# RMSNorm of the input: own tokens in TensorE's three pieces, the other parity streamed, its root applied at the K0 and V0 evictions

### Which function is being tuned?

```python
def rms_norm(x, g):
    xf = x.astype(jnp.float32)
    y = xf * lax.rsqrt(jnp.mean(xf * xf, axis=-1, keepdims=True) + RMS_EPS)
    return (y * g.astype(jnp.float32)).astype(x.dtype)
...
h = rms_norm(x, norm_mix)
z = h @ w_in              # q, k, v of three head groups, pooling inputs u, two gates
...                       # dilated window attention, pooling, gates, w_out
x = x + swiglu(rms_norm(x, norm_ffn))
y = rms_norm(x, norm_final)
```

### What does the change do?

Own tokens are normed piece by piece (384, 384, 260 columns), the pieces of the matmuls. x comes in 24 chunks of four K tiles by one piece into 11 buffers; ScalarE squares a chunk, TensorE sums it by four fp32 matmuls with the matrix of ones into one bank a piece; behind the eighth chunk come one root, one reciprocal and 32 VectorE instructions, one for each K tile, that multiply x by gain and root into hT. The first group of each piece waits for each K tile by itself. The blocks' GpSimd multiplications by the gain and VectorE's folds are gone.

The other parity comes in 32 chunks of two K tiles by 512 tokens into three buffers, one chunk after each of the groups 9 to 40. ScalarE squares it and writes x times gain, without the root, into hO; VectorE adds the squares up, TensorE sums them once for each 512 tokens, and the reciprocal root is kept as a row (rstdO). The evictions of the K0 and V0 pieces on those columns move from ScalarE (a copy) to VectorE (a multiplication by rstdO), those of the three own pieces from VectorE to ScalarE. The pooling sums multiply hO by rstdO first, one more VectorE instruction for each K tile.

```diff
 def events(groups):
-    ev = [("n", i) for i in range(7)]
-    after = {0: [7], 1: [8], 2: [9], 3: [10, 11, 12], 4: [13], 5: [14], 6: [15], 7: [16, 17]}
-    for k, i in enumerate(range(18, NBLK + 1)):
-        after[9 + 2 * k] = [i]
+    ev = [("x", q) for q in range(8)] + [("r", 0)]
+    behind = {1: [("x", 8), ("x", 9)], 2: [("x", q) for q in (10, 11, 12)], 3: [("x", q) for q in (13, 14, 15)] + [("r", 1)],
+              4: [("x", 16), ("x", 17)], 5: [("x", q) for q in (18, 19, 20)], 6: [("x", q) for q in (21, 22, 23)] + [("r", 2)]}
+    for c in range(32):
+        behind[9 + c] = [("s", 0)] * (c == 16) + [("o", c)]
+    behind[41] = [("s", 1)]
...
 def pe():
+        def own_squares(q):
+            p = q // 8
+            n, bank = OWN[p][1], Sb[p % 2]
...
+            PEe.wait_ge(s_sq, q + 1)
+            for k in range(4):
+                ins = PEe.matmul(bank[:, 0:n], lhsT=ones_f[:, :], rhs=sqb[q % 3][:, k, 0:n], start=(q % 8 == 0 and k == 0),
+                                 stop=(q % 8 == 7 and k == 3))
+            ins.then_inc(s_nrm, 1)
...
-                    PEe.wait_ge(s_h, NBLK)
+                    PEe.wait_ge(s_oh, 32)
...
-            if g.gi < 12:
-                PEe.wait_ge(s_h, (6, 12, 17)[g.pi])
...
             for kc in range(g.nkc):
+                if g.gi in (0, 4, 8):
+                    PEe.wait_ge(s_h, 32 * g.pi + kc + 1)
...
 def act():
+        def own_squares(q):
+            n = OWN[q // 8][1]
+            A.wait_ge(s_x[q % NX], 16 * (q // NX + 1))
+            if q >= 3:
+                A.wait_ge(s_nrm, q - 2)
+            A.activation(out=sqb[q % 3][:, :, 0:n], in_=xb[q % NX][:, :, 0:n], func=AF.Square).then_inc(s_sq, 1)
...
+        def other_chunk(c):
+            p, x = c // 16, xo[c % NXO]
+            A.wait_ge(s_xo[c % NXO], 16 * (c // NXO + 1))
...
+            A.activation(out=(sqo[c % 2] if c % 16 else acco)[:, :, :], in_=x[:, :, :], func=AF.Square).then_inc(s_osq, 1)
+            for k in range(2):
+                kc = 2 * (c % 16) + k
+                ins = A.activation(out=hO[:, kc, 512 * p:512 * p + 512], in_=x[:, k, :], func=AF.Copy, scale=gmix[:, kc:kc + 1])
+            ins.then_inc(s_oh, 1)
...
 def dve():
+        def own_tokens(p):
+            c0, n = OWN[p]
+            V.wait_ge(s_rt, p + 1)
+            Vc.inc(V.reciprocal(out=rs[p][:, 0:n], in_=rs[p][:, 0:n]))
+            Vc.wait()
+            for kc in range(KC):
+                V.scalar_tensor_tensor(out=hT[:, kc, c0:c0 + n], in0=xb[(8 * p + kc // 4) % NX][:, kc % 4, 0:n],
+                                       scalar=gmix[:, kc:kc + 1], in1=rs[p][:, 0:n], op0=ALU.mult, op1=ALU.mult).then_inc(s_h, 1)
...
+            elif g.kind in ("k0", "v0") and g.pi >= 3:
...
+                TT(out=cat[:, c0 // 64:(c0 + n) // 64, 1, :], in0=ps[:, 0:n].rearrange("p (b x) -> p b x", x=64),
+                   in1=rstdO[:, c0:c0 + n].rearrange("p (b x) -> p b x", x=64), op=ALU.mult).then_inc(s_evd, 1)
...
-                    Vc.inc(TT(out=s[:, 8:8 + TP], in0=own, in1=hO[:, kc, :], op=ALU.add))
+                    Vc.inc(TT(out=sB[:, 8:8 + TP], in0=hO[:, kc, :], in1=rstdO[:, :], op=ALU.mult))
+                    Vc.wait()
+                    Vc.inc(TT(out=s[:, 8:8 + TP], in0=own, in1=sB[:, 8:8 + TP], op=ALU.add))
...
 def sp():
         def norm_load(i):
...
+            if i >= NX:
+                SP.wait_ge(s_h, 4 * (i - NX + 1))
...
+        def other_load(c):
+            if c == 0:
+                SP.wait_ge(s_h, 96)
+            elif c >= NXO:
+                SP.wait_ge(s_oh, c - NXO + 1); SP.wait_ge(s_osq, c - NXO + 1)
```

More of the change, by code:

```diff
@@ L161, in plan @@
     return groups, loads, gaps, first, order_ab
-NOWN = 17
-NBLK = 33
+NX, NXO = 11, 3
 def events(groups):
-    ev = [("n", i) for i in range(7)]
-    after = {0: [7], 1: [8], 2: [9], 3: [10, 11, 12], 4: [13], 5: [14], 6: [15], 7: [16, 17]}
-    for k, i in enumerate(range(18, NBLK + 1)):
-        after[9 + 2 * k] = [i]
+    ev = [("x", q) for q in range(8)] + [("r", 0)]
[4 more added lines that the diff above has]
+    behind[41] = [("s", 1)]
     for g in groups:
         ev.append(("g", g.gi))
-        for i in after.get(g.gi, []):
-            ev.append(("n", i))
+        ev += behind.get(g.gi, [])
     return ev
@@ L207, in dscr @@
         return nc.dram_tensor(name, list(shape), dt, kind="Internal").ap()
-    x_own = din("x_own", [16, 128, 2048]); x_smp = din("x_smp", [128, KC * NS]); x_oth = din("x_oth", [16, 128, 2048])
+    x_own = [din("x_own%d" % i, [8, 128, 4 * n]) for i, (_, n) in enumerate(OWN)]; x_oth = din("x_oth", [32, 128, 1024])
     x_row = din("x_row", [KC, 128, T])
@@ L250, in build @@
     for g in GR:
-        on_act = g.kind in ("q", "u", "gate") or (g.kind in ("k0", "v0") and g.pi >= 3)
+        on_act = g.kind in ("q", "u", "gate") or (g.kind in ("k0", "v0") and g.pi < 3)
         evA.append((evA[-1] if evA else 0) + on_act)
@@ L324, in build @@
     base = Region(SB_LO, SB_HI)
-    ident_f = base.tile([128, 128], F32); ident_b = base.tile([128, 128], BF16)
+    ident_b = base.tile([128, 128], BF16)
     ones_b = base.tile([128, 128], BF16); ones_f = base.tile([128, 128], F32)
@@ L332, in build @@
     rat = base.tile([128, 4, 8], F32)
-    u_keep = base.tile([128, 16, 12], F32)
     hT_lo = base.at
@@ L343, in build @@
     R = Region(Zs, SB_HI)
-    H0 = R.at
     hO = R.tile([128, KC, TP], BF16)
+    rstdO = R.tile([128, TP], F32)
     W2 = R.at
[L347 to L353, removed]
+    xo = [R.tile([128, 2, 512], F32) for _ in range(NXO)]
+    sqo = [R.tile([128, 2, 512], F32) for _ in range(2)]
+    acco = R.tile([128, 2, 512], F32)
+    R = Region(Zs, SB_HI)
+    xb = [R.tile([128, 4, 384], F32) for _ in range(NX)]
+    sqb = [R.tile([128, 4, 384], F32) for _ in range(3)]
+    rs = [R.tile([128, 384], F32) for _ in range(3)]
     R = Region(W2, SB_HI)
@@ L357, in build @@
     pst = R.tile([128, 4, 2, 1036], BF16)
-    t8 = R.tile([128, 8, 4], F32)
+    t8 = R.tile([128, 8], F32)
     R = Region(Zs, SB_HI)
@@ L363, in build @@
     ssum = R.tile([128, NS], F32)
+    u_keep = R.tile([128, 16, 12], F32)
     R = Region(Zs, SB_HI)
@@ L422, in build @@
     s_tab = sem("bias_tables_loaded")
-    s_x = [sem("x_block_loaded%d" % i) for i in range(10)]
-    s_sq = sem("x_squared"); s_fl = sem("squares_folded"); s_nrm = sem("square_sums_in_psum"); s_sum = sem("token_sums_ready")
-    s_rt = sem("token_roots_ready"); s_xg = sem("x_times_gain"); s_h = sem("h_block_ready")
+    s_x = [sem("x_chunk_loaded%d" % i) for i in range(NX)]; s_xo = [sem("other_x_chunk_loaded%d" % i) for i in range(NXO)]
+    s_sq = sem("x_squared"); s_nrm = sem("square_sums_in_psum"); s_rt = sem("token_roots_ready"); s_h = sem("h_tile_ready")
+    s_osq = sem("other_x_squared"); s_oad = sem("other_squares_added"); s_oh = sem("other_h_ready"); s_ro = sem("other_rstd_ready")
     s_w = [sem("weights_loaded%d" % i) for i in range(NSLOT)]
@@ L451, in build @@
     s_vc = sem("dve_steps"); s_ac = sem("act_steps")
[L454 to L461, removed]
     def n_keys(i):
@@ L490, in build @@
     tb_smp = 8 * NTB
-    CON, TAB = 5, 5
+    CON, TAB = 4, 5
     def own_src(src):
@@ L514, in pe, with other_squares @@
     def pe():
[L515 to L535, removed]
+        def own_squares(q):
+            p = q // 8
+            n, bank = OWN[p][1], Sb[p % 2]
+            if q == 16:
+                PEe.wait_ge(s_rt, 1)
+            PEe.wait_ge(s_sq, q + 1)
[3 more added lines that the diff above has]
+            ins.then_inc(s_nrm, 1)
+        def other_squares(p):
+            PEe.wait_ge(s_oad, 15 * (p + 1)); PEe.wait_ge(s_rt, 3)
+            for k in range(2):
+                ins = PEe.matmul(Sb[p][:, :], lhsT=ones_f[:, :], rhs=acco[:, k, :], start=(k == 0), stop=(k == 1))
+            ins.then_inc(s_nrm, 1)
         def group(g):
@@ L596, in scores @@
                 if h == 0:
-                    PEe.wait_ge(s_rt, NBLK)
+                    PEe.wait_ge(s_rt, 5)
             for k in (range(2) if part == 0 else range(2, len(CH[i]))):
@@ L695, in pe @@
         for kind, i in EV:
-            if kind == "n":
-                norm_block(i)
+            if kind == "x":
+                own_squares(i)
+            elif kind == "s":
+                other_squares(i)
+            if kind != "g":
                 continue
@@ new lines, in own_roots @@
+        def own_roots(p):
+            n = OWN[p][1]
+            A.wait_ge(s_nrm, 8 * p + 8)
+            A.activation(out=rs[p][:, 0:n], in_=Sb[p % 2][:, 0:n], func=AF.Sqrt, scale=1.0 / D, bias=eps_t[:, 0:1]).then_inc(s_rt, 1)
+        def other_chunk(c):
+            p, x = c // 16, xo[c % NXO]
+            A.wait_ge(s_xo[c % NXO], 16 * (c // NXO + 1))
+            if c == 0:
+                A.wait_ge(s_h, 96)
+            if c == 16:
+                A.wait_ge(s_nrm, 25)
+            elif c >= 3:
+                A.wait_ge(s_oad, (c - 2) - (c - 2) // 16)
```

(142 more changed lines are left out.)

9 lines of the change are left out of this document (2 added, 7 removed).

### Where does the old version spend its time?

The page is one execution under the profiler, slowest core; times in us unless marked ns, Lnnn a source line. Parts: engine busy times, 40 slices in busy tenths (PEclk is TensorE's granted clock), DMA queues, the critical chain, the costliest instruction groups (busy, mean ns, idle before and its releaser), DMA issues.

```text
span 7186.4 us, 112690 instructions; the slowest of 8 cores (7146.9 to 7186.4 us)
## 1 busy us (share of the span) xinstructions
PE 6840.0 (95%) x46846; PEld 4526.7 (63%) x46846; DVE 1775.8 (25%) x2962; ACT 843.9 (12%) x1354; POOL 430.8 (6%) x624
## 2 busy tenths in 40 slices
PE   5689999999999988999999999999999999999995
PEld 2455556676677655666666666666666666666663
DVE  5458820133332022211211111100111111100125
ACT  1111000133454100011100000000000000000001
POOL 2210000000000000000000000000000000000000
PEclk9889999999999999999999999999999999999997
DMA  4545678655556645566555555566655555566657
GB/s 130 117 118 151 154 184 192 153 135 117 131 118 127 128 104 116 107 155 151 132 115 115 114 113 113 120 142 140 130 115 115 113 113 113 124 139 139 131 128 172
DMA packets 201324, 938.18 MB, mean 131 GB/s; under 512 B 27552, under 2 KB 32448, under 8 KB 148480
## 3 DMA queue, kind: packets, MB, share of 16 engines
q0 software_dynamic: 86832, 482.42, 37.0%
q1 hardware_dynamic: 114000, 448.55, 19.8%
HBM read 1238.24 MB, written 263.45 MB: 209 GB/s over the span
## 4 chain that ended last, share of the span: by engine, by line
PE 89%; DMA 5%; DVE 2%; issue 2%; SPq 1%; ACT 0%; DVEq 0%; ACTq 0%
PE mb L578 87%; DMA r<-P_d 2%; DMA r<-sg_d 1%; DVE r L911 1%; DVE r L1163 1%; PE tb L612 0%; PE ob L621 0%; PE sb L603 0%; SPq L1292 0%; DMA q_d<-r 0%; ACT r L721 0%; PE sb L535 0%; DMA r<-x_oth 0%; DMA r<-kv_d 0%; DMA r<-x_own 0%
## 5 line engine op out<-in xcount | busy, mean ns | idle before, releaser
L578 PE MATMUL mb<-r,r 128*128 128x384 bf16 (+2 forms) x44608 | 6649.7, 312 | 85.9 <-DVE r L968 58.4
L578 PEld LDWEIGHTS mb<-r,r 128*128 128x128 bf16 x44608 | 4363.2, 98 | 2325.1 <-issue 139.5
L804 ACT ACTIVATE r<-r 128x384 f32<-128x384 f32 (+1 forms) x258 | 125.8, 488 | 3305.3 <-DVE r L996 3305.3
L996 DVE TENSOR_TENSOR r<-mb,r 128x384 f32<-128x384 f32 (+1 forms) x258 | 132.6, 514 | 1056.1 <-PE mb L578 1055.9
L1015 DVE TENSOR_TENSOR r<-mb,r 128x384 f32<-128x384 f32 (+1 forms) x288 | 144.9, 512 | 985.4 <-PE mb L578 977.2
L1004 DVE TENSOR_TENSOR r<-mb,r 128x384 bf16<-128x384 f32 (+1 forms) x258 | 132.6, 514 | 955.3 <-PE mb L578 955.3
L1182 POOL DMA_DIRECT2D r<-w_in x152 | 81.5, 536 | 2224.6 <-PE mb L578 2191.9
L1066 DVE SCALAR_TENSOR_TENSOR r<-r,sb 128x384 f32<-128x384 f32 (+1 forms) x224 | 111.1, 531 | 251.5 <-PE sb L603 242.7
L968 DVE TENSOR_TENSOR r<-mb,r 128x384 f32<-128x384 f32 (+1 forms) x96 | 49.1, 512 | 468.4 <-PE mb L578 398.9
L939 DVE COPY r<-mb 128x384 f32<-128x384 f32 x144 | 74.1, 514 | 348.7 <-PE mb L578 343.2
L1182 POOL DMA_DIRECT2D r<-w_down x160 | 84.5, 531 | 1206.9 <-PE mb L578 1197.5
(11 more groups left out here) (111 smaller groups left out, 1670.7 us busy)
## 6 DMA issues: line engine op xcount, KB each, us to landing
r<-w_in POOLq DMA_DIRECT2D x152, 1024.0 KB, 11.2
r<-w_gate POOLq DMA_DIRECT2D x86, 1024.0 KB, 8.9
r<-w_upf POOLq DMA_DIRECT2D x86, 1024.0 KB, 9.2
r<-w_down POOLq DMA_DIRECT2D x128, 608.0 KB, 8.9
xa_d<-r SPq DMA_DIRECT2D x96, 514.0 KB, 4.9
r<-xa_d SPq DMA_DIRECT2D x96, 514.0 KB, 11.1
ks<-ck SPq DMA_DIRECT2D x72, 512.0 KB, 4.2
vs<-cv SPq DMA_DIRECT2D x72, 512.0 KB, 4.2
```

The costliest lines, as they stand in the source:

```text
L578: ins = PEe.matmul(mb[g.gi % NMB][:, 0:g.n], lhsT=tile(kc), rhs=rhs(kc), start=(kc == 0), stop=(kc == g.nkc - 1))
L804: A.activation(out=sg_t[k % 4][:, 0:n], in_=sg_t[k % 4][:, 0:n], func=AF.Silu).then_inc(s_sl, 1)
L996: TT(out=sg_t[k % 4][:, 0:n], in0=ps[:, 0:n], in1=rstdB[:, c0:c0 + n], op=ALU.mult).then_inc(s_evd, 1)
```

### What were the times without the change?

| | before |
|---|---|
| median of 3 runs | 7184.26 us (7179.78 to 7207.07) |
| the profiled execution's own time | 7187.47 us |
| its span, slowest core | 7186.4 us (cores 7146.9 to 7186.4) |
| busy, TensorE matmul | 6840.0 us (95%) |
| busy, VectorE | 1775.8 us (25%) |
| busy, ScalarE | 843.9 us (12%) |
| busy, GpSimd | 430.8 us (6%) |
| chain that ended last | PE 89%, DMA 5%, DVE 2% |

### Faster or slower?

New time over old: 0.9868, so faster.

The kernel takes 7089.7 us median (7081.5 to 7099.8) where before took 7183.1 (7179.8 to 7207.1): ratio 0.9868, 95% interval 0.9844 to 0.9891, 93 us less. The profiled execution has a span of 7090.6 us on core 5, its slowest.

What follows compares the result with a forecast made beforehand. The prediction took the first half millisecond to be bound by latency, not an engine. K0 starting near 320 us instead of 490 gains 170, less 15 given back in the K0 stage: about 155 us, so 7032 us, range 6995 to 7080.

Steps and rivals of the forecast that it cites:

- round trips: First half millisecond: each token block's square, fold, sum, root and scale, with K0 waiting for the last; the change removes them.
- The own phase ends near 180 us.: Own tokens: squares, scalings and four q jobs at 13.9 us (56 us) were to be done near 180 us.
- The first step: Start of the own tokens: piece 0, 6.3 MB beside a weight tile, should be squared near 45 us.
- Ten jobs, 139 us, follow, and the other parity hides in them.: Between own tokens and K0: ten jobs hide the other parity's work; K0 starts near 320 us instead of 490.
- The prediction's own way to the slower side: Other parity's 32 loads don't overlap, 14.41 us each, 461 us; K0 near 640, end near 7350; slower by over 0.5% 0.03.
- VectorE sets the K0 stage's pace, 28.6 us per job; 16 jobs lose some 15 us.: K0 and V0 jobs: VectorE's added work makes 28.6 us per job against 27.76, giving back some 15 us.
- The terms as written: VectorE per K0 or V0 job: eight steps of 3.06 us, two added multiplies at 1.3, two evictions near 0.65.

### Why was the prediction right in direction and too large in size?

The kernel was forecast at 7032 us, 152 us less; it took 7090 us, 93 us less, outside the range given (6995 to 7080). On cores 0 to 3, which won 97 us, some 55 us are missing, and they split roughly so: 33 before the first K0 job, 4 more than forecast in the K0 and V0 jobs and behind them, and 19 in later stages that hold the same work.

**What made it faster.** Before the change the other parity's x came in blocks of 64 tokens into two buffers. A block was loaded, squared by ScalarE and folded by VectorE; behind the folds VectorE scaled the block before, which freed a buffer, and only then was the next block asked for. With TensorE's sums moved out of the way such a turn still took 14.25 us, where the two groups of 32 matmuls beside it need 9.3. In the ten q, k and v jobs ahead of the first K0 job TensorE stood idle for 73 of 256 us and had a granted clock of 0.83. After the change x runs through three buffers that are free again after 2.3 us of ScalarE, and loads run ahead: the ten jobs took 162 us in place of 255. That is the main cause of the measured gain, shown from both sides. The old kernel with only its sums moved by one group and the loads of 14 of its 16 blocks left out did the ten jobs in 158 us, with all of the old work on VectorE and GpSimd still in it. The new kernel with one buffer in place of three took 238 us there and 7195 us in all, as long as before. TensorE's place in order at each block's sum, which the prediction put into "round trips", is a smaller part: moved alone, it gave 24 us. The own tokens won another 46 us (236.8 to 191.2); what in the change gave them was not tried by a run.

**"The own phase ends near 180 us."** It ended at 191 us on the median of cores 0 to 3 and at 198 us on the slowest core. The first step was right: the first piece of 384 tokens was squared at 45.0 us, as forecast near 45. Not counted was that ScalarE squares the next chunks only behind the eviction of the group just ended: TensorE waited for them six times 1.7 to 2.1 us, 11 us in all. And the squares of three chunks cost 9.67 us where 8.1 were reckoned, in stretches whose granted clock is 0.73 and 0.74. This part was read from the trace, not tried.

**"Ten jobs, 139 us, follow, and the other parity hides in them."** This is the step that failed, and the largest single term of the miss: the ten jobs took 162 us, so the loads of the other parity did not hide. TensorE's columns are worth 139, and ScalarE and VectorE had room (78 and 51 of 163 us busy). With 29 of the 32 chunks of x not loaded and all engine work kept the ten jobs took 146 us, so the loads cost about 17 of the 23 us, and that kernel's median of 7067 us lies inside the forecast range. The mean DMA share of the ten jobs was 0.93, but a high share alone is not the loss: from 300 to 350 us it was 0.97, and TensorE was busy throughout. What hurt, as the trace reads (no run tried it by itself), is the start. The first chunks can't be asked for before the own tokens are done, since their buffers lie on those of the own x (185.65 us), and four weight tiles are asked for between 186.65 and 198.69; the fourth chunk, asked for at 193.84, then took 28.55 us of the chain of waits, where the largest such piece of before had 14.41. VectorE's additions stand behind a late chunk and its evictions behind them (an eviction at 224.90 right behind an addition that had waited 13.68). TensorE's waits on the slowest core, 5.7 us for evictions, 4.2 for a weight tile and 4.1 for a sum of squares, all end by 284 us. The Trainium skill, on the page "TensorE: Matmul & The Clock Gate", section "Architectural detail: the array is 16× 32×32, not 1× 128×128", says that ScalarE and VectorE take their instructions strictly in order; the trace agrees, in the eviction at 224.90. The prediction's own way to the slower side, loads that do not overlap at 14.41 us a chunk, came in small: ScalarE waited ten times for a chunk, 48.2 us in all, and most of it was hidden behind matmuls.

**"VectorE sets the K0 stage's pace, 28.6 us per job; 16 jobs lose some 15 us."** The mechanism was right: a job took 28.77 us and the 16 K0 and V0 jobs 13 us more than before. The terms as written add up to 28.4 us, not 28.6, and 28.6 against 27.76 is 13 us over 16 jobs, not 15, so the close agreement in size is in part luck. What the prediction did not see is that the two additions do not each cost their share: with the pooling sums' multiplication taken out, or with the two evictions back on ScalarE, the 16 jobs took 445.9 us in both cases, against 457.5 with both.

**A wait that was not foreseen.** With VectorE behind, the last V0 eviction and its store come late, and the next q eviction needs that store's staging buffer: TensorE stood 7.7 us on the slowest core, and the four jobs behind the K0 and V0 jobs took 63.1 us in place of 57.3. With either of VectorE's two additions taken away they took 55.8.

**What is not accounted for.** Cores 0 to 3 end those four jobs 116 us earlier than before (at 876.6 us in place of 992.8, medians); over the whole kernel they win 97. The other 19 us went in later stages that hold the same work; the one of gates, mix and output projection took 1021 to 1036 us in the profiles of this case with equal code, so it can't be told whether the change has a share in them. The profile of the kernel after also shows a granted clock of 0.81 on its slowest core from 900 to 1000 us, which the prediction could not price.

### What carries over to other kernels?

Before counting the work of a stage, follow one buffer around: what must finish before its next load is asked for. If landing time stands inside that loop, look there before taking work out: here the loads left out alone brought a stretch from 231 to 158 us with all of the work still in it. And work for an engine off the critical path was free up to the pace of the one on it, and only what went beyond was paid for: add up all that a change gives to that engine per job and takes from it, gaps between dependent instructions included, and look at the spare time (here 1.8 us in 27.8, and 1.55 us of evictions taken away) before giving it two things.

Transfers that "hide" in a stage need a look of their own, at its start above all. A mean DMA share does not decide it: 0.97 cost TensorE nothing where the loads ran ahead, while the first chunks, asked for together with four weight tiles, came late and held the evictions.

### What did the runs show of the hardware that was not expected?

```profile
850.00:1000.00 150.00, 150.00 (x854) 92.79 (x853) 8.45 (x28) 11.74 (x24) 4.78 (x9) 0.81 0.75 186
...
850.00:1000.00 150.00, 150.00 (x854) 92.69 (x853) 8.46 (x28) 11.26 (x23) 4.75 (x9) 0.81 0.77 184
...
850.00:1000.00 150.00, 145.19 (x990) 96.69 (x988) 8.62 (x29) 13.39 (x28) 5.31 (x10) 0.99 0.84 206
...
850.00:1000.00 150.00, 144.58 (x974) 95.33 (x972) 7.96 (x29) 13.28 (x30) 5.28 (x10) 0.98 0.85 208
```

The Trainium skill, on the page "TensorE: Matmul & The Clock Gate", section "Seeing it yourself", describes a current limiter that takes the whole die to 13/16 of the clock, 0.81. The level agrees; that it takes the whole die does not, since cores 6 and 7 kept 0.99 and 0.98. What set it off is not shown by any run here.
